# Two of eight input chunks issued from another engine's DMA queue in a hybrid decoder layer

## What was changed

SyncE issues chunks 2, 4, 5, 6 and 7 after the two parts of chunk 0. ScalarE issues chunks 1 and 3 as the first instructions of its program, before its table load. Destinations, semaphores and the order in which the chunks are used stay.

```diff
@@ -230,7 +230,7 @@
         def _(sp):
             sp.dma_start(chunk_raw(0)[:, :, 0:OWN + VA], ins["first"][0:1, :, 0:OWN + VA].rearrange("k p c -> p k c")).then_inc(chunk_loaded[0], 16)
             sp.dma_start(chunk_raw(0)[:, :, OWN + VA:XW], ins["first"][0:1, :, OWN + VA:XW].rearrange("k p c -> p k c")).then_inc(keys0_loaded, 16)
-            for c in range(1, NC):
+            for c in (2, 4, 5, 6, 7):
                 sp.dma_start(chunk_raw(c), ins["first"][slice(*CHUNKS[c])].rearrange("k p c -> p k c")).then_inc(chunk_loaded[c], 16)
             sp.wait_ge(dec_padded, 1)
@@ -292,6 +292,8 @@
         @block.scalar
         def _(act):
+            for c in (1, 3):
+                act.dma_start(chunk_raw(c), ins["first"][slice(*CHUNKS[c])].rearrange("k p c -> p k c")).then_inc(chunk_loaded[c], 16)
             load_table(nc, EXP_LN_SET)
```

## What the kernel has to compute

```python
def _layer(x, mem, w_in, w_a2, b_a, gla_nw, w_mkv, w_out, ln_g, ln_b):
    proj = x @ w_in
    gq, gk, gv, gg, ga, sq, sk, sv, sg, mq, mg = _split_cols(proj)
    log_a = jax.nn.log_sigmoid((ga @ w_a2 + b_a).astype(jnp.float32)) / GLA_GATE_NORM
    o_gla = _gla(...)          # 4 heads, state carried along the tokens
    ...
    o_sb = _stick_breaking(sq, sk, sv)      # 4 heads, strictly causal
    o_mem = _mem_attn(mq, mem, w_mkv)       # 4 heads
    mix = jnp.concatenate([o_gla * silu(gg), o_sb * silu(sg), o_mem * silu(mg)], axis=-1)
    y = mix @ w_out
    return _layer_norm(ALPHA * x + y, ln_g, ln_b)
```

## Where the time went without the edit

| | |
|---|---|
| median of 3 runs | 362.55 us |
| the profiled execution, its own time | 361.4 us |
| its span on the slowest core (core 6) | 359.7 us |
| spans of all cores | 358.3 to 359.7 us |
| TensorE products busy | 348.5 us, 97% |
| VectorE busy | 272.5 us, 76% |
| ScalarE busy | 211.0 us, 59% |
| moved by DMA | 41.69 MB, mean 116 GB/s |

### Its profile

How to read it: one execution, slowest core, us unless ns; L and a number is a source line. 1 busy time by engine, 2 the same in 40 slices (tenths; PEclk the granted TensorE clock), 3 DMA queues, 4 the chain that set the end, 5 groups by cost and what they waited for, 6 DMA issues and landing times.

```text
span 359.7 us, 6734 instructions; the slowest of 8 cores (358.3 to 359.7 us)
## 1 busy us (share of the span) xinstructions
PE 348.5 (97%) x2639; PEld 332.8 (93%) x2639; DVE 272.5 (76%) x511; ACT 211.0 (59%) x410; POOL 45.5 (13%) x78
## 2 busy tenths in 40 slices
PE   7999999999999999999999999999999999999991
PEld 7899999999998899988999889988999899999881
DVE  3768999684886868668688776987788787797456
ACT  3678789773555346543565434754589898681322
POOL 8601000020100000000002000030222425100002
PEclk9999999999999999999999999999999999999998
DMA  7987433312033000330003300153369587830003
GB/s 184 307 276 251 164 119 117 118 24 117 2 119 118 2 0 4 115 118 0 2 1 119 117 2 0 54 182 116 120 234 306 209 305 245 232 117 2 2 0 118
DMA packets 7819, 41.69 MB, mean 116 GB/s; under 512 B 873, under 2 KB 1418, under 8 KB 3820
## 3 DMA queue, kind: packets, MB, share of 16 engines
q1 hardware_dynamic: 7356, 40.74, 33.7%
q10 hardware_dynamic: 432, 0.52, 0.4%
HBM read 40.21 MB, written 1.05 MB: 115 GB/s over the span
## 4 chain that ended last, share of the span: by engine, by line
PE 78%; DVE 8%; DMA 7%; ACT 5%; issue 1%; SPq 0%; DVEq 0%; ACTq 0%
PE bank L1831 40%; PE bank L1952 10%; PE bank L2018 6%; PE bank L1879 4%; PE bank L1868 4%; PE bank L654 3%; DMA gate<-in_w_own 3%; PE bank L1845 2%; PE bank L1846 2%; DMA gate<-in_memT 2%; DVE x_lo L449 2%; DMA x_raw<-in_first 2%; PE bank L718 1%; PE bank L1976 1%; PE bank L1936 1%; ACT x_hi L307 1%
## 5 line engine op out<-in xcount | busy, mean ns | idle before, releaser
L1831 PE MATMUL bank<-wvka_lo,x_hi 128*128 128x272 f32 (+1 forms) x224 | 64.7, 289 | 0.0
L1831 PE MATMUL bank<-wvka_hi,x_lo 128*128 128x272 f32 (+1 forms) x224 | 64.3, 287 | 0.0
L1831 PE MATMUL bank<-wvka_hi,x_hi 128*128 128x272 f32 (+1 forms) x224 | 64.1, 286 | 0.0
L1157 ACT ACTIVATE keep<-bank 128x512 f32<-128x512 f32 x28 | 16.8, 599 | 53.5 <-PE bank L1846 53.5
L1831 PEld LDWEIGHTS bank<-wvka_hi,x_hi 128*128 128x128 f32 x224 | 42.3, 189 | 0.3
L1831 PEld LDWEIGHTS bank<-wvka_hi,x_lo 128*128 128x128 f32 x224 | 42.2, 189 | 0.3
L1831 PEld LDWEIGHTS bank<-wvka_lo,x_hi 128*128 128x128 f32 x224 | 42.3, 189 | 0.0
L1483 DVE TENSOR_TENSOR wT_lo<-bank,wT_hi 128x512 fp32r<-128x512 f32 (+1 forms) x32 | 21.6, 674 | 24.9 <-ACT wT_hi L1193 24.6
L1467 DVE TENSOR_TENSOR_SCAN prod<-keep,carry 128x256 f32<-128x256 f32 x56 | 39.5, 747 | 0.0
L1193 ACT ACTIVATE wT_hi<-bank 128x512 fp32r<-128x512 f32 (+1 forms) x32 | 18.7, 585 | 32.1 <-PE bank L1868 32.0
L1952 PE MATMUL bank<-kd_hi,x_hi 128*128 128x256 f32 x112 | 31.7, 283 | 0.7 <-DVE kd_lo L1553 0.7
(11 more groups left out here) (341 smaller groups left out, 1059.7 us busy)
## 6 DMA issues: line engine op xcount, KB each, us to landing
x_raw<-in_xT SPq DMA_DIRECT2D x7, 1024.0 KB, 6.0
x_raw<-in_x_pre SPq DMA_DIRECT2D x5, 1024.0 KB, 6.4
x_raw<-in_w_gate SPq DMA_DIRECT2D x4, 1024.0 KB, 5.8
wo_raw<-in_w_out SPq DMA_DIRECT2D x4, 1024.0 KB, 9.4
x_raw<-in_w_gv SPq DMA_DIRECT2D x3, 1024.0 KB, 7.3
x_raw<-in_w_own SPq DMA_DIRECT2D x4, 512.0 KB, 9.5
x_raw<-in_w_mem SPq DMA_DIRECT2D x2, 1024.0 KB, 6.1
x_own<-in_x_pre SPq DMA_DIRECT2D x2, 1024.0 KB, 7.6
```

Source lines behind the costliest of these rows:

```text
L1157: last = nc.scalar.activation(buf[:, s], z, ACT.Sigmoid, scale=scale)
L1831: last = nc.tensor.matmul(out, a, b, start=start, stop=stop)
```

## A guess before measuring

The prediction took input transfers to bound the kernel where the change acts. A 0.7 us loss at two thirds against a 0.3 us gain at one third gave +0.3 us, 362.8 us, range 361.2 to 364.1.

## Timing with the edit

Run time went up by 0.66%.

The changed kernel takes 365.02 us (364.43 to 365.11, 5 runs), the kernel before 362.72 us (362.01 to 363.07, 5 runs). The ratio is 1.0066, 95% interval 1.0055 to 1.0078: slower by 2.3 us. The profiled execution of before (361.4 us) lies 1.3 us under this median and that of after (365.02 us) on its own, so spans of the two differ by more than the times do (3.3 us on the slowest cores). Some executions of every kernel here are several per cent longer, with the cores of a die at a lower granted clock; ratios and intervals leave them out.

A forecast was written before the change was run, and what follows sets the result against it.

The forecast's parts named there:

- issuing wasn't the limit: Start of the kernel: SyncE issues three chunks in 1.37 us, 0.46 each; a chunk then takes 1.5 to 2.2 us to arrive.
- a later table load would cost nothing: ScalarE's start: two added issues delay the table load about 0.92 us, free because ScalarE idles 1.59 us before first data.
- the input transfers bound this stage: Chunk stream: ScalarE and TensorE wait for chunks 1 and 2; DMA engines 0.97 busy at 330 GB/s, 8.65 to 15 us.
- no gain could come from an earlier chunk 1: After the stream: TensorE waits 0.28 us for ga_own behind the same bytes; 0.3 us allowed if two queues start faster.
- how late chunk 0 comes: Start of the stream: if chunks 0 and 1 share the engines evenly, chunk 0 lands near 5.6 us instead of 3.69.
- the price of lateness: TensorE's stream: constant products end near 10.1 us, 1.4 us late; idle 0.43 and 0.28 us absorb half, 0.7 us remains.
- The weighing: Whole kernel: a loss of 0.7 us at two thirds against a gain of 0.3 at one third gives +0.3 us.
- the rival of 361.1 us: Kernel start: second queue fills the engines, all chunks and w_own land 1.5 us earlier, 361.1 us; chance of faster 0.25.

## Review

### Why the prediction was wrong

It forecast 362.8 us, no measurable change, within 361.2 to 364.1. The kernel took 365.02 us, 0.66% more than before.

The main cause: the two transfers on ScalarE's queue run beside chunk 0, the first data that TensorE needs, on the same DMA engines, and make it late. On the slowest core ScalarE saw chunk 0 at 7.50 us, where the kernel before had it at 3.69. TensorE idled 3.83 us and then ran at about half its pace. Since that engine bounds the kernel from there on (busy 96% of the span), the lateness went through to the end: with only the order changed, chunk 1 ahead of chunk 0 on a single queue, the kernel lost 0.58% (0.36 to 0.80); with TensorE kept busy up to chunk 0 by twelve more constant products the changed kernel took only 0.07% more than the kernel before (from 0.12% less to 0.26% more), as against 0.61% for the same transfers on the same chip without them.

Point by point:

- That issuing wasn't the limit, and that a later table load would cost nothing, was right. With the load put back in front of the two issues the loss was 0.61% (0.45 to 0.76), that of the change itself.
- That the input transfers bound this stage held mainly up to chunk 1. From 8.65 to 15 us TensorE was busy 5.92 of 6.35 us in the kernel before, so it had little slack to take up a late start.
- That no gain could come from an earlier chunk 1, as later data gates TensorE, is untested: nothing that ran had chunk 0 in time and chunk 1 early.
- **Step that failed: how late chunk 0 comes.** The prediction let chunk 0 share evenly with chunk 1 and put it at 5.6 us. It was seen at 4.6 to 5.1 us on four cores, better than that, and at 7.3 to 7.5 us on the other four, and the metric is the slowest core. The share itself was near even: up to 4.7 us SyncE's queue had moved 0.25 MB on the slowest core and ScalarE's 0.29. But a transfer has landed when its last packet has. 117 of the 128 packets of chunk 0's first part had started by 4.7 us, the last at 6.95 us, and a sum by mean rates doesn't see that. By 7.5 us ScalarE's queue had moved 0.67 MB, chunk 1 and two thirds of chunk 3, and SyncE's 0.41 MB. The prediction also left out that chunk 3 stands behind chunk 1 on the same queue; but with chunk 3 alone on it, chunk 0 was still seen as late as 7.0 us. The Trainium skill, "DMA: Bandwidth & Descriptors", section "Issuing engines are not separate DMA queues", says that transfers of different issuing engines run on the same 16 DMA engines and interleave; the trace agrees, with 0.67 against 0.41 MB.
- **Step that failed: the price of lateness.** The prediction took the time from chunk 0 to the end of the constant products at its old value (2.97 and 1.50 us). After 3.83 us of idle time they were 3.98 (7.50 to 11.48) and 2.76 us. On the slowest core, chunk 1's products began 5.2 us later (8.68 to 13.89) and the stream ended 4.3 us later (20.26 to 24.52), since only the gaps in the stream were there to absorb it; waits behind the stream took up 0.9 us more, and the spans of the two slowest cores differ by 3.3 us. The prediction had 0.7 us left after absorbing 0.7; what it had too small was the 1.4 us of lateness, not what absorbs it. How the loss divides between the idle time and the slow products after it isn't settled. Twelve more constant products, which kept TensorE busy up to chunk 0, took 1.8 us off the changed kernel (364.97 to 363.20 us, the kernel before at 362.79), but the kernel before, which they might help too, wasn't run with them. Moving the six constant products from behind chunk 0 to ahead of it brought back only about 0.9 us, though chunk 0's fourth to sixth products were then 0.12 to 0.13 us apart. In the kernel before, TensorE idled 0.24 us ahead of chunk 0 and had its full pace from 5.57 us.
- **Step that failed: the weighing.** A loss of 0.7 us at two thirds and a gain of 0.3 us at one third were averaged to +0.3 us; the loss alone would have given 363.3 us, still 1.8 short. The gain, and the rival of 361.1 us, rested on two queues filling the DMA engines while the first is slow. On four cores they did: up to 4.7 us these moved 169 to 171 GB/s, where the cores of the kernel before moved 121 to 149. Chunk 0 was late there all the same, and the stream ended at 21.4 to 21.9 us, before at 19.4 to 20.3. On the other four, the slowest among them, the two queues moved less, 106 to 116 GB/s.

What stays open: why the cores fall into two groups. The four on which chunk 0 comes at 7.3 us or later are those with 106 to 116 GB/s up to 4.7 us; what slows them isn't known. A run with chunk 3 alone issued from ScalarE at 4.7 us, after chunk 0, was meant to show whether a second queue costs in itself; it took 0.82% (0.58 to 1.07) more than before, but chunk 3 came 2.6 to 4.3 us late in it, so it doesn't say.

### What to carry to other kernels

A second DMA queue runs on the same engines: what it changes for certain is the order. Before moving a transfer to another queue, ask which transfer is needed first and what will now run beside it; keep the first one alone. Price the slowest core, and the last packet of the transfer rather than its mean rate. And where TensorE waits for the first data, the wait can cost twice, as here, once as itself and once as slow products after it; cheap products that last until the data comes hold the second part down.

### What the runs showed of the hardware

- TensorE's pace after idle time. Products of 272 columns were 0.22 us apart after 3.83 us idle, 0.12 us when warm. On core 1 of the changed kernel the slow stretch lasted from 8.31 to about 14.5 us, at a granted clock of 0.53; on core 2 the granted clock reads 1.00 from 8.65 to 15 us, though its rows were as slow up to about 13 us. The Trainium skill, "TensorE: Matmul & The Clock Gate", Part 1, gives the array two states, 1.2 and 2.4 GHz, the lower one when it has been idle; the rows agree: 272 columns in 0.22 us are 1.2 GHz.
- The two queues that started together shared nearly by packets, not by bytes. By 7.5 us core 1 of the changed kernel had 277 packets of SyncE's queue and 232 of ScalarE's, but 0.41 and 0.67 MB: ScalarE's are 3136 bytes long, chunk 0's on SyncE's queue 2112 and 1024. The Trainium skill, "DMA: Bandwidth & Descriptors", section "Queues, rings and completion order", has each DMA engine go round the queues that have work, packet by packet; the counts are near to that, though they don't show the order on one engine.
- The second queue did not get past the backlog of the first. A 392 KB transfer issued on ScalarE's queue at 4.68 us, with SyncE's chunks waiting, had its first packet at 9.02 us and landed 9.8 us after its issue; chunks that SyncE issued from 3.59 us on took 11.6. Up to 9.2 us it moved 0.01 MB while SyncE's queue moved 1.15. What held it back was not found.
- The table load did not hold ScalarE's own DMA issues back: with the load first in the program (0.82 to 2.10 us), both issues went out from 0.85 us.
- VectorE and GpSimd in each other's way. The cast of chunk 0's x took 0.29 to 0.40 us on seven cores of the changed kernel, but 1.35 us on core 3, where chunk 0 landed just ahead of a GpSimd memset of 128x1024:

```profile
5.14 1.35 DVE L543 CAST x_hi<-x_raw 128x256 fp32r<-128x256 f32 x1 [3.79 <-DMA x_raw<-in_first]
5.33 0.95 POOL L272 MEMSET att<- 128x1024 f32 x1
...
7.01 0.40 PE L607 MATMUL bank<-wvka_hi,x_hi 128*128 128x272 f32 x1 [2.52 <-DVE x_lo L545]
```

  The cast ends at 6.49 us, 0.2 us after the memset. So on that core a chunk seen at 5.14 us starts TensorE only at 7.01, and with chunk 1 first on one queue a chunk seen at 5.3 to 5.6 us did the same (casts of 0.87 to 1.23 us) on five cores. The Trainium skill, "SBUF — State Buffer", section "SBUF: two separate sides", says that a VectorE operation in a two-port mode and a GpSimd operation exclude one another for a whole instruction, whichever starts first. The rows agree in that the cast ends only after the memset; they list the cast as starting 0.19 us before it, so they don't show which held the port.
